# Differential attention in a two-block transformer kernel: other steps for the quarters of the output projection, and another first guess for the head norms

## The chip, the cores and the metric

The kernel runs on 1 core of one Trainium2 chip. Its metric is the device time of an execution in microseconds (us). The time before is the median of 3 runs: 1373.63 us (1370.37 to 1374.38).

## The reference, cut to what matters

The program computes two transformer layers (latent attention, then differential attention, each with a convolutional feed-forward network) and a hybrid layer with a mixture of experts, for one sequence of 256 tokens of width 1024 in float32. The change touches the second layer's mixer:

```python
DIFF_HEADS = 8; HD = 64; S = 256; D = 1024

def diff_mixer(x, w_qkv, lam_p, subln_g, w_o, layer_idx):
    q, k, v = split(x @ w_qkv)            # 8 heads, two maps of 64 per head, values of 128
    sc = q @ k.T * scale - slope * |i - j|
    p = softmax(sc)
    a = p[:, 0] - lam * p[:, 1]
    o = a @ v                              # 128 features per head
    o = rms_norm(o, subln_g) * (1 - lam_init)   # over the 128 features of each head
    return o.reshape(s, 1024) @ w_o
```

`rms_norm(o)` is o * rsqrt(mean(o*o) + 1e-6) * g. The output projection is 1024 by 1024.

## The kernel before

The program is written out by hand, one instruction stream for each engine, with semaphores between them. TensorE multiplies in three passes for a float32 product: every weight piece of 128x2048 numbers is split by ScalarE into a high part (`high_of`, L1281) and by GpSimd into a low part (L611), and `product` (L649, L650, L651) issues high times high, high times low, low times high. At most four pieces are held as parts (`PARTS`), and `split(last)` on ScalarE makes the high parts in order up to piece `last`; each waits until TensorE is done with the piece four before it.

The differential attention is a pipeline over 11 steps, s = 0 to 10 (so the eighth step is s = 7 and the tenth is s = 9). TensorE does in step s (`attention`): the scores of head s (L748), then whatever `diff_beside(s)` puts beside, then the transposes of the probabilities of head s-2 (L761), then probabilities times values of head s-3 (L774). VectorE adds the bias and takes the maxima (L1816, L1823), later normalizes the probabilities of the head before (L1834 to L1850). ScalarE copies the transposed probabilities out of PSUM (L1318) and takes the exponentials (L1371).

Two heads share one PSUM bank for their outputs (bank 3 for all pairs). When the second head of a pair is done, ScalarE sums the squares of four 128x128 blocks (`head_out`, L1292) and makes a first guess of the reciprocal root (`guess`, L1306); VectorE refines it with one Newton step (`refined`, L1678, L1683, L1686) and writes the scaled outputs (`outputs_scaled`, L1976), which frees bank 3. TensorE's L774 of the next pair waits for that bank. TensorE then transposes the pair's outputs (`outputs_transposed`, L659, in steps 6, 8 and 10 and once behind the loop), ScalarE and VectorE write their high and low parts (L1323, L1707), and a quarter of the output projection can run: `square_out(.., n, 1)`, 24 matmuls of 128x512 for each of four quarters, into banks 4 to 7. The transposed probabilities and the transposed outputs share bank 2, so each waits until the other is moved out of it.

The quarters before stand in steps 8 and 10 and two behind the loop:

```python
elif s in (8, 10):
    moved(pe, G[f"diff_t{s // 2 - 4}"])
    square_out("diff_o", W["diff_wo"], X, s // 2 - 4, 1)
```

ScalarE's functions come from tables, and a load (ACT_TABLE_LOAD) stands in its stream wherever the compiler put one. `load_table(func)` (L1314) is a one-column activation written to have a table loaded early.

Of the kernel before, what the change touches and what calls it, by code (L numbers as in the profile page):

```python
# [31 lines left out]
ACT = mybir.ActivationFunctionType  # L32
AX = mybir.AxisListType.X

P = 128
# [73 lines left out]
def plan():  # L109


    G, A, BANK, TURN = {}, {}, [], []
# [68 lines left out]
    def diff_beside(s):  # L181
        if s in (6, 8, 10):
            groups(f"diff_t{s // 2 - 3}", 1, [2])
        if s in (0, 4):
            groups(f"diff_v{s // 4}", 2, [4, 5])
        elif s in (1, 3, 5):
            groups(f"diff_q{s}", 1, [6])
        elif s == 8:
            groups("diff_o", 4, [4, 5, 6, 7])

    attention("diff_att", diff_beside, ([0, 1, 7], 2, 3), paired=True)
# [21 lines left out]
    W, w = {}, 0  # L213
# [11 lines left out]
def build(nc, A, cst, out):  # L225
    G, A_, BANK, TURNS, W = plan()
    ctx = ExitStack()
    with ctx:
# [3 lines left out]
        def sem(name):  # L232
            return ctx.enter_context(nc.semaphore(name))
# [22 lines left out]
        eps_t = sb("eps_t", [P, 9])  # L256
# [67 lines left out]
        ss_o, rs_o = sb("ss_o", [P, 16]), sb("rs_o", [P, 16])  # L324
# [22 lines left out]
        down_squares = sem("down_squares")  # L347
        post_squares = sem("post_squares")
        neg_max, exped, probs = sem("neg_max"), sem("exped"), sem("probs")
        pair_squares = sem("pair_squares")  # L350
        o_ready, scored, diag_ready = sem("o_ready"), sem("scored"), sem("diag_ready")
        rectified, gate_scaled = sem("rectified"), sem("gate_scaled")
        lam_dots, lam_exps = sem("lam_dots"), sem("lam_exps")
# [18 lines left out]
        def moved(eng, g):  # L372
            eng.wait_ge(bank_moved[BANK[g]], TURNS[g] + 1)
# [255 lines left out]
        def _(pe):  # L629
# [98 lines left out]
            def square_out(name, p0, x, first=0, n=None):  # L728

                blocks = x[0].shape[1]  # L730
                by_token(G[name], p0 + first, x, [2] * (n or blocks // 2), [512, 512], lambda c, t: 2 * t + c,
                         2 * first, blocks)
# [61 lines left out]
            X = (xh, xl)  # L794
# [159 lines left out]
            def diff_beside(s):  # L954
                if s in (6, 8, 10):
                    outputs_transposed(s // 2 - 3)
                if s in (0, 2, 4, 6):
                    by_token(G[f"diff_v{s // 4}"], W["qkv"] + 5 + s, X, [4], [512], k_from=2 * (s % 4), k_all=KT)
                elif s in (1, 3, 5):
                    two_heads(G[f"diff_q{s}"], W["qkv"] + 5 + s)  # L960
                elif s in (8, 10):
                    moved(pe, G[f"diff_t{s // 2 - 4}"])
                    square_out("diff_o", W["diff_wo"], X, s // 2 - 4, 1)
                if s in (3, 7):
                    for t in range(NT):
                        moved(pe, G[f"diff_v{s // 4}"] + t)
# [306 lines left out]
        def _(act):  # L1273
# [9 lines left out]
            def split(last):  # L1283


                while ready[0] <= min(last, W["end"] - 1):
                    high_of(ready[0], WIDTH[ready[0]])
                    ready[0] += 1
# [15 lines left out]
            def guess(dst, sums, width):  # L1304

                act.activation(dst, sums, ACT.Abs_reciprocal_sqrt, bias=eps_t[:, 0:1],  # L1306
                               scale=1.0 / width).then_inc(guessed, 1)
# [3 lines left out]
            def load_table(func):  # L1311

                loads[0] += 1
                act.activation(eps_t[:, loads[0]:loads[0] + 1], eps_t[:, 0:1], func)  # L1314
# [41 lines left out]
            def attention(name, biased, output, between=None):  # L1356
                heads, maps = STAGES[name]
                sc, tr, ou = A_[name]
                for s in range(heads + 3):
                    c = s % 2  # L1360
                    if maps == 2:
                        between(s)
                        if 2 <= s < heads + 2:
                            g = tr[s - 2]
                            copy(g, pT[:, s % 2].rearrange("p k q -> p (k q)"), bank[BANK[g]][:, :])
                    if s < heads:
                        act.wait_ge(neg_max, heads_done[0] + s + 1)
                        for j in range(maps):
                            for t in range(NT):
                                held = bank[BANK[sc[s, j]]][:, t * S:t * S + S]  # L1370
                                ins = act.activation(held if j else prob(s, 0, maps, t),  # L1371
                                                     sc_sb[:, c, j, t, :] if biased else held, ACT.Exp,
                                                     bias=att[:, 1, c, j, t:t + 1], scale=-1.0,
                                                     accum_out=att[:, 2, c, j, t:t + 1])
                                if biased:
                                    ins.then_inc(exped, 1)
                                elif t == NT - 1:
                                    ins.then_inc(bank_moved[BANK[sc[s, 0]]], 1)
                    if between and maps == 1:
                        between(s)  # L1380
                    if s == heads and name == "mla_att":
                        load_table(ACT.Abs_reciprocal_sqrt)
                    if maps == 1 and 2 <= s < heads + 2:
                        g = tr[s - 2]
                        copy(g, pT[:, s % 2].rearrange("p k q -> p (k q)"), bank[BANK[g]][:, :])
                    if s >= 3:
                        output(ou[s - 3], s - 3, bank[BANK[ou[s - 3]]])
                heads_done[0] += heads
# [123 lines left out]
            def diff_beside(s):  # L1512
                if s in (6, 8, 10):
                    outputs_high(s // 2 - 3)
                split(min(W["qkv"] + s + 8, W["diff_wo"] + (s + 2) // 2 - 2 if s > 6 else W["ffn1"]))
                if s in (1, 3, 5):
                    two_heads(G[f"diff_q{s}"], QKV[5 + s])
                elif s in (2, 6):
                    for t in range(NT):
                        g = G[f"diff_v{s // 4}"] + t  # L1520
                        copy(g, vtok[:, t, 512 * (s // 4):512 * (s // 4) + 512], bank[BANK[g]][:, :])

            def head_out(g, hd, b):

                if hd % 2:
                    full(act, g)
                    for x in range(4):
                        at = 2 * (hd - 1) + x
                        squares(ss_o[:, at:at + 1], b[:, P * x:P * x + P], score[:, x // 2, P * (x % 2):P * (x % 2) + P],
                                pair_squares)  # L1530
                    act.wait_ge(pair_squares, 2 * (hd + 1))
                    guess(rs_o[:, 2 * hd - 2:2 * hd + 2], ss_o[:, 2 * hd - 2:2 * hd + 2], P)

            attention("diff_att", True, head_out, diff_beside)
            split(W["diff_wo"] + 5)
            outputs_high(3)
            out_sums(group_banks(G["diff_o"]))
# [766 lines left out]
```

## Time and profile before

| | |
|---|---|
| median of 3 runs | 1373.63 us (1370.37 to 1374.38) |
| profiled execution | 1370.21 us, its span 1368.4 us |
| mean granted TensorE clock | 0.987 of full |
| busy | PE 1288.6 us (94%), ACT 543.3, POOL 568.4, DVE 510.7 |
| differential attention, from the first scores to the last quarter | about 360 to 464 us of the span |

Each row of a timeline below is one instruction or a run of like ones: its start and length in us, the engine, the line, what it writes and reads, how often, and in brackets the idle time of the engine before it and what released it. PE is TensorE's matmul, DVE VectorE, ACT ScalarE, POOL GpSimd, SP SyncE, which issues the DMAs. A granted clock of 1.00 is 2.4 GHz, of 0.50 is 1.2 GHz.

### The profile page before, as it was taken

Reading aid. Unit: us, or ns where it says so; the run is one execution under the profiler, and the core shown is the slowest. Engines: PE = TensorE matmul, PEld = TensorE weight load, DVE = VectorE, ACT = ScalarE, POOL = GpSimd, SP = SyncE. Lnnn points to the kernel's source line nnn. Section 1 sums busy time; section 2 is a strip of 40 time slices with the busy share of each in tenths; the row PEclk is TensorE's granted clock in tenths of the full one; section 3 lists DMA queues with packets and bytes.
Section 4 is the critical chain, followed back from the end, with each engine's and each line's share of the span. In section 5 each row is a group of like instructions: output and inputs, shape, how many; then the busy total and the mean of one; then the engine's idle time right before and its main releaser. Section 6 shows DMA issues by size and latency. Waiting matters only on the chain.

```text
span 1368.4 us, 20038 instructions
## 1 busy us (share of the span) xinstructions
PE 1288.6 (94%) x7971; PEld 962.0 (70%) x7971; DVE 510.7 (37%) x1307; ACT 543.3 (40%) x844; POOL 568.4 (42%) x132
## 2 busy tenths in 40 slices
PE   6999999999996899999999799999999999999996
PEld 5867899998985799999877688864444444454442
DVE  2333544445265444444657264341112111121112
ACT  4544655556475355555544465331111111111112
POOL 5532688885952278888568655400000000000000
PEclk9999999999998999999999999999999999999998
DMA  8633466654633266665456343599999999999994
GB/s 265 202 90 92 148 200 198 194 187 152 216 124 92 62 182 188 190 196 175 132 176 200 123 132 131 191 422 428 428 428 428 428 428 429 429 429 429 428 428 173
DMA packets 154821, 341.22 MB, mean 249 GB/s; under 512 B 8473, under 2 KB 119418, under 8 KB 142202
## 3 DMA queue, kind: packets, MB, share of 16 engines
q1 hardware_dynamic: 154746, 340.18, 67.2%
q8 instruction: 53, 0.87, 0.3%
q14 instruction: 22, 0.18, 0.0%
HBM read 339.10 MB, written 1.05 MB: 249 GB/s over the span
## 4 chain that ended last, share of the span: by engine, by line
PE 73%; DMA 15%; DVE 5%; ACT 3%; POOL 2%; issue 1%; SPq 0%; ACTq 0%; DVEq 0%
PE bank L649 16%; PE bank L651 16%; PE bank L650 16%; DMA ring<-in_w 10%; PE bank L1211 10%; PE bank L1237 5%; DMA xspare<-in_w 4%; PE bank L1163 2%; PE bank L748 2%; POOL parts L611 2%; PE bank L659 1%; PE bank L1193 1%; ACT parts L1281 1%; PE bank L774 1%; PE bank L1097 1%
## 5 line engine op out<-in xcount | busy, mean ns | idle before, releaser
L611 POOL TENSOR_TENSOR parts<-raw,parts 128x2048 fp32r<-128x2048 f32 (+4 forms) x128 | 568.2, 4464 | 313.8 <-ACT parts L1281 313.8
L649 PE MATMUL bank<-xh,parts 128*128 128x256 f32 x1032 | 290.0, 281 | 12.1 <-ACT room L1318 5.9
L650 PE MATMUL bank<-xl,parts 128*128 128x256 f32 x1032 | 287.6, 279 | 0.0
L651 PE MATMUL bank<-xh,parts 128*128 128x256 f32 x1032 | 287.6, 279 | 0.0
L1281 ACT ACTIVATE parts<-raw 128x2048 fp32r<-128x2048 f32 (+4 forms) x128 | 235.9, 1853 | 33.3 <-PE bank L649 18.3
L1211 PE MATMUL bank<-ring,room 128*64 128x512 f32 x768 | 226.2, 594 | 8.9 <-DMA ring<-in_w 6.1
L649 PEld LDWEIGHTS bank<-xh,parts 128*128 128x128 f32 x1032 | 196.0, 190 | 18.8 <-issue 10.6
L650 PEld LDWEIGHTS bank<-xl,parts 128*128 128x128 f32 x1032 | 196.2, 190 | 0.8
L651 PEld LDWEIGHTS bank<-xh,parts 128*128 128x128 f32 x1032 | 196.1, 190 | 0.0
L1211 PEld LDWEIGHTS bank<-ring,room 128*64 128x64 f32 x768 | 73.3, 137 | 112.8 <-issue 112.8
L649 PE MATMUL bank<-parts,xh 128*128 128x512 f32 (+5 forms) x304 | 114.4, 376 | 8.3 <-DVE room L1795 2.7
L1237 PE MATMUL bank<-ring,room 128*64 128x512 f32 x384 | 113.3, 595 | 0.7 <-ACT room L1637 0.7
L651 PE MATMUL bank<-parts,xl 128*128 128x512 f32 (+5 forms) x304 | 112.0, 368 | 0.0
L650 PE MATMUL bank<-parts,xh 128*128 128x512 f32 (+5 forms) x304 | 111.7, 368 | 0.0
L1637 ACT ACTIVATE room<-bank 128x512 f32<-128x512 f32 x16 | 9.6, 597 | 193.6 <-PE bank L1222 193.6
L651 PE MATMUL bank<-parts,hl 128*128 128x512 f32 x192 | 75.6, 394 | 0.0
L649 PE MATMUL bank<-parts,hh 128*128 128x512 f32 x192 | 74.6, 389 | 0.8 <-POOL parts L611 0.8
L650 PE MATMUL bank<-parts,hh 128*128 128x512 f32 x192 | 75.3, 392 | 0.0
L1458 ACT ACTIVATE room<-bank,room 128x256 f32<-128x256 f32 x64 | 32.7, 561 | 102.2 <-PE bank L651 101.0
L649 PEld LDWEIGHTS bank<-parts,xh 128*128 128x128 f32 x304 | 58.3, 192 | 20.4 <-issue 4.6
L1318 ACT ACTIVATE room<-bank 128x512 f32<-128x512 f32 (+1 forms) x75 | 41.1, 581 | 77.8 <-PE bank L659 35.2
L1237 PEld LDWEIGHTS bank<-ring,room 128*64 128x64 f32 x384 | 34.5, 137 | 50.2 <-issue 48.0
(253 smaller groups left out, 1802.3 us busy)
## 6 DMA issues: line engine op xcount, KB each, us to landing
ring<-in_w SPq DMA_DIRECT2D x71, 2048.0 KB, 23.1
raw<-in_ffn_w_up SPq DMA_DIRECT2D x88, 512.0 KB, 5.0
room<-in_w SPq DMA_DIRECT2D x12, 2048.0 KB, 20.2
raw<-in_ffn_w_down SPq DMA_DIRECT2D x44, 512.0 KB, 4.0
xspare<-in_w SPq DMA_DIRECT2D x11, 2048.0 KB, 26.6
raw<-in_w_in SPq DMA_DIRECT2D x40, 512.0 KB, 4.5
raw<-in_diff_w_qkv SPq DMA_DIRECT2D x24, 512.0 KB, 4.6
raw<-in_mla_w_o SPq DMA_DIRECT2D x8, 512.0 KB, 4.1
```

Of the source, the lines that this page charges most:

```text
L611: pool.tensor_tensor(low[:, p % PARTS, 0:n], raw[:, p % RING, 0:n], high[:, p % PARTS, 0:n], ALU.subtract).then_inc(low_ready, 1)
L649: first = pe.matmul(out_, a[0], b[0], start=start, stop=False)
L650: pe.matmul(out_, a[0], b[1], start=False, stop=False)
L651: return first, pe.matmul(out_, a[1], b[0], start=False, stop=stop)
L659: ins = pe.transpose(b[0:cols, at:at + rows], src, ident[0:rows, 0:rows])
L748: ins = pe.matmul(b[:, t * S:t * S + S], qs[n][:, t * P:t * P + P], ks[n], start=n == 0, stop=n == len(qs) - 1)
L1163: ins = pe.matmul(bank[2 + k // 4][:, P * (k % 4):P * (k % 4) + P], xn[:, t, P * k:P * k + P], Sel[:, t].rearrange("p e c -> p (e c)"), st ...
L1211: ins = pe.matmul(bank[x][CAP * e:CAP * e + CAP, :], XgT[:, k, CAP * e:CAP * e + CAP], rows_of(j, x, e, k, EF), start=k == 0, stop=k == KT ...
L1237: ins = pe.matmul(bank[1 + hf][CAP * e:CAP * e + CAP, :], hidT[:, k, CAP * e:CAP * e + CAP], rows_of(j, 2, e, k, D)[:, 512 * hf:512 * hf + ...
L1281: act.activation(high[:, p % PARTS, 0:n], raw[:, p % RING, 0:n], ACT.Copy).then_inc(high_ready, 1)
L1318: act.activation(dst, src, func, scale=scale).then_inc(bank_moved[BANK[g]], 1)
L1458: act.activation(fbuf[b][a], bank[b][:, a * S:a * S + S], ACT.Identity, bias=par(3, a), scale=par(1, a)).then_inc(centre, 1)
```

## The change

The first quarter of the output projection goes from step 8 to step 7, the second from step 10 to step 9; the third and fourth stay behind the loop. ScalarE's `split` takes the pieces of that projection one step earlier. The guess of the head norms is no longer one Abs_reciprocal_sqrt but a logarithm and an exponential: exp(-0.5 * ln(mean + eps)), the second waiting on a semaphore (`logged`) of the first. Behind the loop, `load_table` names Abs_reciprocal_sqrt for the norms that follow.

```diff
@@ def plan
         elif s in (1, 3, 5):
             groups(f"diff_q{s}", 1, [6])
-        elif s == 8:
+        elif s == 7:
             groups("diff_o", 4, [4, 5, 6, 7])
@@ def _(pe)
-                elif s in (8, 10):
-                    moved(pe, G[f"diff_t{s // 2 - 4}"])
-                    square_out("diff_o", W["diff_wo"], X, s // 2 - 4, 1)
+                elif s in (7, 9):
+                    moved(pe, G[f"diff_t{(s - 7) // 2}"])
+                    square_out("diff_o", W["diff_wo"], X, (s - 7) // 2, 1)
@@ def _(act)
-                split(min(W["qkv"] + s + 8, W["diff_wo"] + (s + 2) // 2 - 2 if s > 6 else W["ffn1"]))
+                split(min(W["qkv"] + s + 8, W["diff_wo"] + (3 if s < 9 else 4)))
...
-                    guess(rs_o[:, 2 * hd - 2:2 * hd + 2], ss_o[:, 2 * hd - 2:2 * hd + 2], P)
+                    r = rs_o[:, 2 * hd - 2:2 * hd + 2]
+                    act.activation(r, ss_o[:, 2 * hd - 2:2 * hd + 2], ACT.Ln, bias=eps_t[:, 0:1],
+                                   scale=1.0 / P).then_inc(logged, 1)
+                    act.wait_ge(logged, hd // 2 + 1)
+                    act.activation(r, r, ACT.Exp, scale=-0.5).then_inc(guessed, 1)
 
             attention("diff_att", True, head_out, diff_beside)
+            load_table(ACT.Abs_reciprocal_sqrt)
             split(W["diff_wo"] + 5)
```

On TensorE, in step 7, the piece of the difference between the two programs in which the first quarter ends and its old place begins (L649 to L651 are the quarter's products, L761 the transposed probabilities of head 5, L774 the values of head 4, L659 the transposed outputs of heads 2 and 3):

```order
+L651 MATMUL bank<-parts,xl 128x512
 L761 MATMUL bank<-cs,xn 128x128 x4
 L774 MATMUL bank<-room 128x128 x4
 L659 MATMUL bank<-cs,room 128x128 x4
-L649 MATMUL bank<-parts,xh 128x512
-L650 MATMUL bank<-parts,xh 128x512
-L651 MATMUL bank<-parts,xl 128x512
```

The 24 matmuls now stand ahead of L761 of head 5 and no longer behind L659; the second quarter moves in the same way, to a place ahead of L761 of head 7.

On ScalarE, in steps 6 to 9, behind the squares (L1292) of heads 2 and 3 and then of heads 4 and 5 (L1533 is the logarithm, L1536 the exponential of the changed program; L1306 was the guess):

```order
-L1306 ACT_TABLE_LOAD
-L1306 ACTIVATE rs_o<-ss_o,eps_t 128x4
-L1318 ACTIVATE room<-bank 128x512
-L1371 ACT_TABLE_LOAD
+L1533 ACT_TABLE_LOAD
+L1533 ACTIVATE rs_o<-ss_o,eps_t 128x4
+L1536 ACT_TABLE_LOAD
+L1536 ACTIVATE rs_o<-rs_o 128x4
+L1281 ACTIVATE parts<-raw 128x2048
+L1318 ACTIVATE room<-bank 128x512
 L1371 ACTIVATE xn,att<-room,att 128x256 x2
```

A table load stands ahead of the logarithm and another ahead of the exponential; the load ahead of the softmax's exponentials (L1371) is gone, and a weight piece (L1281) is split ahead of the copy of the transposed probabilities (L1318).

Behind the squares of the last pair, heads 6 and 7:

```order
 L1292 ACTIVATE score,ss_o<-bank 128x128 x4
-L1306 ACTIVATE rs_o<-ss_o,eps_t 128x4
+L1533 ACT_TABLE_LOAD
+L1533 ACTIVATE rs_o<-ss_o,eps_t 128x4
+L1536 ACT_TABLE_LOAD
+L1536 ACTIVATE rs_o<-rs_o 128x4
+L1314 ACT_TABLE_LOAD
+L1314 ACTIVATE eps_t<-eps_t 128x1
 L1281 ACTIVATE parts<-raw 128x2048
```

Where one guess without a load stood, there are now three loads and three activations, ahead of the split of the next weight piece.

## Rows read from the trace of the kernel before

**Rows 1.** The page: the chain by engine, and GB/s in 40 slices of the span.

```profile
PE 73%; DMA 15%; DVE 5%; ACT 3%; POOL 2%; issue 1%; SPq 0%; ACTq 0%; DVEq 0%
GB/s 265 202 90 92 148 200 198 194 187 152 216 124 92 62 182 188 190 196 175 132 176 200 123 132 131 191 422 428 428 428 428 428 428 429 429 429 429 428 428 173
```

**Rows 2.** PE's waits over the span: us in total, times, longest us.

```profile
PE bank L774 <- DVE room L1976: 13.4, 3, 7.1
```

**Rows 3.** Timeline of PE, steps 7 to 10 and behind the loop.

```profile
417.95 0.66 PE L761 MATMUL bank<-cs,xn 128*128 128x128 f32 x4
425.70 2.05 PE L774 MATMUL bank<-room 128*128 128x128 f32 x8 [7.10 <-DVE room L1976]
...
434.06 0.60 PE L761 MATMUL bank<-cs,xn 128*128 128x128 f32 x4
434.49 1.06 PE L774 MATMUL bank<-room 128*128 128x128 f32 x8
...
440.74 2.04 PE L774 MATMUL bank<-room 128*128 128x128 f32 x8 [4.68 <-DVE room L1976]
442.58 1.06 PE L659 MATMUL bank<-cs,room 128*128 128x128 f32 x4
...
450.85 0.48 PE L649 MATMUL bank<-parts,xh 128*128 128x512 f32 x1
...
456.45 0.60 PE L659 MATMUL bank<-cs,room 128*128 128x128 f32 x4
458.62 0.51 PE L649 MATMUL bank<-parts,xh 128*128 128x512 f32 x1 [1.56 <-DVE xl L1707]
```

**Rows 4.** Timeline of ACT, steps 6 to 10 and behind the loop.

```profile
419.74 1.28 ACT L1306 ACT_TABLE_LOAD   x1
...
421.23 0.58 ACT L1318 ACTIVATE room<-bank 128x512 f32<-128x512 f32 x1
...
423.12 0.51 ACT L1371 ACTIVATE xn<-room,att 128x256 f32<-128x256 f32 x1
...
425.01 0.19 ACT L1371 ACTIVATION_READ_ACCUMULATOR bank<-room,att 128x1 f32 x1
...
435.58 0.28 ACT L1292 ACTIVATE score<-bank 128x128 f32<-128x128 f32 x1 [0.30 <-PE bank L774]
...
436.74 1.28 ACT L1306 ACT_TABLE_LOAD   x1
438.04 0.30 ACT L1306 ACTIVATE rs_o<-ss_o,eps_t 128x4 f32<-128x4 f32 x1
...
452.51 1.90 ACT L1281 ACTIVATE parts<-raw 128x2048 fp32r<-128x2048 f32 x1
457.09 0.69 ACT L1323 ACTIVATE xh<-bank,st 128x512 fp32r<-128x512 f32 x1 [2.68 <-PE bank L659]
```

**Rows 5.** Timeline of DVE over the same steps.

```profile
423.40 0.82 DVE L1683 TENSOR_SCALAR st<-rs_o,st 128x1 f32<-128x1 f32 x4
...
425.66 0.17 DVE L1834 RECIPROCAL att<-att 128x4 f32<-128x4 f32 x1
...
427.95 0.15 DVE L1850 COPY att<-att 128x1 f32<-128x1 f32 x1
...
438.44 0.82 DVE L1683 TENSOR_SCALAR st<-rs_o,st 128x1 f32<-128x1 f32 x4 [1.35 <-ACT rs_o L1306]
...
457.81 0.75 DVE L1707 SCALAR_TENSOR_TENSOR xl<-bank,st,xh 128x512 fp32r<-128x512 f32 x1 [2.75 <-ACT xh L1323]
```

**Rows 6.** Stretches: length, busy us (instructions) of PE, PEld, DVE, ACT, POOL, granted clock, DMA share, GB/s.

```profile
428.00:430.00 2.00, 2.00 (x10) 1.74 (x9) 0.74 (x2) 1.36 (x2) 0.00 (x0) 0.82 0.00 0
445.00:446.00 1.00, 1.00 (x4) 0.77 (x4) 0.15 (x1) 1.00 (x1) 0.00 (x0) 0.60 0.00 0
488.00:490.00 2.00, 0.33 (x2) 0.33 (x3) 0.98 (x3) 1.99 (x5) 2.00 (x2) 1.00 0.00 0
490.00:492.00 2.00, 2.00 (x12) 2.00 (x11) 1.93 (x6) 1.70 (x1) 2.00 (x1) 0.54 0.45 135
```

More of the change, by code:

```diff
@@ L349, in build @@
         neg_max, exped, probs = sem("neg_max"), sem("exped"), sem("probs")
-        pair_squares = sem("pair_squares")
+        pair_squares, logged = sem("pair_squares"), sem("logged")
         o_ready, scored, diag_ready = sem("o_ready"), sem("scored"), sem("diag_ready")
```

## The prediction

> **What bounds the kernel now.** I read the chain that ended last first: three quarters of it is TensorE, and DMA has most of the rest [rows 1]. The DMA share belongs to the last third: GB/s stand at 428 from the twenty-eighth slice on, while the slices around the differential attention (the eleventh to fourteenth) move 62 to 216 [rows 1]. So ahead of the experts a microsecond counts where TensorE waits for it, and as the experts' weights are requested only when the ring's slots have been left by the work before, a gain in the second layer should move their stream as a whole. Next come TensorE's waits. The longest in total inside the two layers is the one in question: the values of a pair's first head (L774) wait three times for VectorE's scaling of the pair before (L1976), 13.4 us [rows 2]. The timeline shows where: 7.10 us ahead of 425.70, in step 7, 4.68 us ahead of 440.74, in step 9 [rows 3]; the remaining 1.6 us are in step 5. Steps 7 and 9 have no work beside, while steps 8 and 10 carry a quarter of the projection. ScalarE's and VectorE's timelines then tell what ends these waits: squares, a table load of 1.28 us, the guess of 0.30 us, the Newton step, the scaling [rows 4, 5].
>
> A quarter costs 456.45 - 450.85 = 5.60 us at the full clock [rows 3].
>
> **The sum, in the order of the program.** Times are on the axis of the profiled execution.
>
> *Step 4, first pair.* The guess takes a second load and a second activation here, but the load ahead of the next softmax goes: 0.3 us more on ScalarE. The guess itself comes 1.28 + 0.30 + 0.02 = 1.60 us later. VectorE is busy with head 4 until later than that; I set 0.
>
> *Step 7.* TensorE is free for the first quarter at 417.95, where L761 of head 5 stood [rows 3]. The inputs are there: the pair's high and low parts are made in step 6, and the banks are left by then (bank 7 still holds a score of head 7, but VectorE reads that first, and the fourth group comes 4.2 us into the quarter). The quarter ends at 423.55, L761 at 424.15. L774 stays at 425.70 if VectorE is not held up by the new guess. That one starts from the load at 419.74: 1.28 + 0.30 + 1.28 + 0.30 and three gaps of 0.02 make 422.96, and VectorE asks for it at 423.40 [rows 4, 5]. So the longer guess is covered here by 0.44 us of VectorE's own work on head 6.
>
> Queued behind that guess on ScalarE are now a split of 1.90 us, the copy of 0.58, and the four exponentials of head 7, 425.01 + 0.19 - 423.12 = 2.08 [rows 4]: done at 427.3 (neighbours overlap by 0.1) where it was 425.2. This is the late one next. VectorE's normalization of head 7 takes 427.95 + 0.15 - 425.66 = 2.44 us [rows 5] and stands ahead of the low part of the transposed pair (L1707, 0.75): 430.45. Until then bank 2 is taken, so L761 of head 6 starts at 430.50. Before, with the quarter in front, it started at 434.06 [rows 3]: **3.56 us gained**.
>
> *Steps 8 and 9.* From L761 of head 6 the chain runs through L774 and the squares to the guess; that has 1.60 us more, and VectorE did wait for it (1.35 us at 438.44 [rows 5]), so nothing covers it. L774 of head 6 goes from 440.74 to 440.74 - 3.56 + 1.60 = 438.78. The second quarter lies beside: 430.50 + 0.43 + 1.06 + 5.60 + 0.60 = 438.2, inside by 0.6.
>
> *Step 10 and behind.* Values of head 6, transposes, values of head 7: 1.06 + 0.60 + 1.06, less overlaps of 0.2, 441.3. Squares 436.74 - 435.58 = 1.16, then load, logarithm, load, exponential, 3.2; then the table for the later norms, 1.6, and the last split, 1.90: 449.1. The last pair's high part (0.69) and low part (0.75) follow: 450.5. The third quarter needs only the pair transposed in step 10 and runs beside all this, about 441.9 to 447.5. The fourth then starts at 450.5, before it was 458.62 [rows 3]: **8.1 us gained** so far. The order of SP's DMAs and of GpSimd's subtractions is unchanged; the pieces of this projection and of the next network become free earlier, so no load comes later.
>
> *The clock.* Between 424.0 and 430.5 TensorE would have only L774 and L659, about 1.5 us of work. After both waits of before the clock was at half: L774 took 2.04 and 2.05 us against 1.06, the four transposes 1.06 against 0.60 [rows 3]; it was full again 3 us after work began (0.82 on average in 428 to 430) and 5 us after it the second time (0.60 in 445 to 446) [rows 6]. A shorter pause was enough as well: in 488 to 490 PE worked for 0.33 us of 2.00, and at 490 to 492 the granted clock is 0.54 [rows 6], though the pause of 1.56 us ahead of 458.62 cost nothing [rows 3]. The pause to come, 3.2 us behind one of 1.6, is nearest to the ones that did. I take it that the clock falls there once: L761 and L774 of heads 6 and 5 run at half, 0.46 + 0.98 = 1.44 us on the chain. The rest of the slow stretch falls on the second quarter, whose 0.6 us of room grow by those 1.44. **Net gain 8.1 - 1.44 = 6.6 us.**
>
> The one price that no row shows is a table load right behind an activation of four columns. The nearest rows: a load takes 1.28 and the activation behind it starts 0.02 later (436.74 + 1.28, then 438.04) [rows 4]. Below, it could hide under nothing, since ScalarE runs in order; above, the later load could wait for the result to be written. I take 0.02.
>
> The Trainium skill (ScalarE: Activation LUTs, What ACT_TABLE_LOAD costs) says that a switch of tables costs 1283 ns for the load and about 1380 ns for a drain, 2.66 us in all. The 1.28 agrees with the rows; the drain does not show in them. Charged to the four loads of rival 4, it would turn the 6.6 into 1.1.
>
> **Rivals.**
>
> 1. *The clock does not fall* (for: 1.5 us of work splits the pause in two; against: the fall at 490). Gain 8.1: 1365.5 us.
>
> 2. *It falls a second time*, ahead of the fourth quarter, where 447.5 to 450.5 holds only four transposes. For: the fall at 490 behind a pause of under 2 us. Against: the pause of 1.56 at the same place did nothing. A stretch of 3 to 5 us at half over the fourth quarter costs about 2: gain 4.6, 1369.0 us.
>
> 3. *The logarithm and the exponential share a table*, so that the loads vanish. Against: the compiled program has two loads in each of the four guesses. If they cost nothing, the loads' 2.6 us leave each guess; the quarters on TensorE then set the pace, and the fourth starts near 450.7 even with the slow clock: gain 7.9, 1365.7 us. The Trainium skill (ScalarE: Activation LUTs, Table sets: the hidden batching unit) states this rule: a logarithm and then an exponential need one load, since one set has both. By that rule this rival, but the compiled order speaks against it.
>
> 4. *A load behind a short activation waits for it.* Four such loads lie on the chain (one each in steps 6, 8 and 10, and the one for the later norms). Each microsecond of such a wait costs 4; from 1.65 on the gain is gone. Taking 1.28 again for each, 5.1: gain 1.5, 1372.1 us. For: no row of before excludes it. Against: the loads there start at once behind longer activations.
>
> 5. *Slower: the clock stays at half from the pause in step 8 through the second, third and fourth quarters*, because work there now comes in pieces with pauses between. Place: 430 to 465. Price: 5.60 us more for each quarter at half, 16.8, less 6.6: 10.2 slower, 1383.8 us. It decides once more than some 13 us of matmul time has been run at half. Against: the clock came back within 3 and 5 us both times.
>
> 6. *The gain is not passed on*: something later, such as the experts' stream, starts at its old time. Against: every slot is released by work behind the second layer. 1373.6 us.
>
> **How the numbers follow.** Forecast 0.47, rivals in order 0.12, 0.22, 0.04, 0.05, 0.05, 0.05. The profiled execution took 1370.2 us, 3.4 less than the median of the runs; the gain does not depend on that. 1370.2 - 6.6 = 1363.6 on its own axis, and on the median 1373.6 - 6.6 = **1367.0 us**. The range goes from 1362.5 (rivals 1 and 3, 1365.5, and the 3 us by which the quickest run lies below the median) to 1371.5 (rival 2, and half of what rival 4 would take); it leaves out 5 and 6 and most of 4. About 0.3%, 4.1 us, can be told from no change. Faster by more: the forecast, rivals 1 and 3 and over half of 2, 0.76; slower by more: 0.05; the same: 0.19.
>
> **What would show it.** Right: L774 of head 4 still near 425.7 behind a filled step 7; L761 of head 6 near 430.5 and waiting for VectorE's L1707, behind the exponentials of head 7; two loads of 1.28 in each guess; the fourth quarter 6 to 8 us earlier and waiting for ScalarE's split. Wrong: an idle gap of over 0.1 us between logarithm and load (rival 4), a clock below 1.00 in the third or fourth quarter (2 or 5), a start of the experts' stream that has not moved (6).

## The result, and the profile after the change

| | before | after |
|---|---|---|
| median of the runs | 1372.22 us (1370.37 to 1375.31, 8 runs) | 1362.03 us (1360.58 to 1369.42, 8 runs) |
| profiled execution | 1370.21 us, span 1368.4 | 1361.37 us, span 1359.6 |
| mean granted TensorE clock | 0.987 | 0.992 |

The ratio is 0.9927, 95% interval 0.9906 to 0.9948: faster, by 10.2 us of the two medians where 6.6 were forecast. Against the 1373.63 of before the forecast was a ratio of 0.9952, just outside that interval, and 1362.03 lies 0.5 us under the range of 1362.5 to 1371.5.

The page of the changed kernel: the span, the busy time of each engine and the chain that ended last by engine. TensorE still has the largest part of the chain; as before [rows 1], the experts' stream gives the DMA part.

```profile
span 1359.6 us, 20047 instructions
...
PE 1285.8 (95%) x7971; PEld 958.3 (70%) x7971; DVE 510.5 (38%) x1307; ACT 549.0 (40%) x853; POOL 568.2 (42%) x132
...
PE 72%; DMA 15%; DVE 5%; ACT 4%; POOL 2%; issue 2%; SPq 0%; ACTq 0%; DVEq 0%
```

TensorE's timeline through the stretch, from the scores of head 7 to L678, a run of 32 unused products (`keep_clock`) that both kernels issue behind the fourth quarter:

```profile
416.23 1.14 PE L748 MATMUL bank<-room 64*128 64x256 f32 x8
417.30 0.50 PE L649 MATMUL bank<-parts,xh 128*128 128x512 f32 x1
...
425.05 1.13 PE L774 MATMUL bank<-room 128*128 128x128 f32 x8 [1.53 <-DVE room L1981]
...
429.72 0.63 PE L761 MATMUL bank<-cs,xn 128*128 128x128 f32 x4 [3.11 <-DVE xl L1712]
430.19 1.73 PE L774 MATMUL bank<-room 128*128 128x128 f32 x8
...
438.63 1.13 PE L774 MATMUL bank<-room 128*128 128x128 f32 x8
...
441.77 0.51 PE L649 MATMUL bank<-parts,xh 128*128 128x512 f32 x1 [0.67 <-DVE xl L1712]
...
447.91 0.65 PE L659 MATMUL bank<-cs,room 128*128 128x128 f32 x4 [0.35 <-DVE st L1985]
450.13 0.50 PE L649 MATMUL bank<-parts,xh 128*128 128x512 f32 x1 [1.56 <-DVE xl L1712]
...
457.32 7.44 PE L678 MATMUL bank<-xh 128*128 128x512 f32 x32
```

The first quarter now stands at 417.30, where 7.10 us of waiting stood [rows 3]; of that wait 1.53 is left. In front of head 6's transposes (L761) 3.11 us are new, and L774 behind it is slow (1.73 where the full clock takes 1.06). The fourth quarter starts at 450.13 instead of 458.62. In what follows **the stretch** is L748 of head 7 to L678: 47.36 us before (416.88 to 464.24), 41.09 now. The rows of before at its two ends, and at the experts' first product (L1163):

```profile
416.88 1.14 PE L748 MATMUL bank<-room 64*128 64x256 f32 x8
...
464.24 7.44 PE L678 MATMUL bank<-xh 128*128 128x512 f32 x32
...
901.40 3.81 PE L1163 MATMUL bank<-room,xn 128*128 128x128 f32 x32 [1.52 <-DVE room L2192]
```

ScalarE's timeline at the guess of heads 2 and 3 and behind it, and at the end of the stage:

```profile
419.08 1.28 ACT L1533 ACT_TABLE_LOAD   x1
420.37 0.30 ACT L1533 ACTIVATE rs_o<-ss_o,eps_t 128x4 f32<-128x4 f32 x1
420.69 1.28 ACT L1536 ACT_TABLE_LOAD   x1
421.98 0.21 ACT L1536 ACTIVATE rs_o<-rs_o 128x4 f32<-128x4 f32 x1
422.09 1.90 ACT L1281 ACTIVATE parts<-raw 128x2048 fp32r<-128x2048 f32 x1
423.90 0.58 ACT L1318 ACTIVATE room<-bank 128x512 f32<-128x512 f32 x1
424.37 0.50 ACT L1371 ACTIVATE xn<-room,att 128x256 f32<-128x256 f32 x1
...
446.82 1.90 ACT L1281 ACTIVATE parts<-raw 128x2048 fp32r<-128x2048 f32 x1
448.63 0.66 ACT L1323 ACTIVATE xh<-bank,st 128x512 fp32r<-128x512 f32 x1
```

The two loads are there, each 1.28, and the second starts 0.02 after the logarithm ends. The split and the copy hold head 7's exponentials (L1371) until 424.37.

VectorE's timeline: the Newton step of heads 2 and 3, the normalization of head 7, the low part of the transposed pair, and the Newton step of heads 4 and 5.

```profile
422.75 0.82 DVE L1688 TENSOR_SCALAR st<-rs_o,st 128x1 f32<-128x1 f32 x4
...
426.47 0.18 DVE L1839 RECIPROCAL att<-att 128x4 f32<-128x4 f32 x1 [1.38 <-ACT bank L1371]
...
428.83 0.74 DVE L1712 SCALAR_TENSOR_TENSOR xl<-bank,st,xh 128x512 fp32r<-128x512 f32 x1
...
436.33 0.82 DVE L1688 TENSOR_SCALAR st<-rs_o,st 128x1 f32<-128x1 f32 x4 [2.86 <-ACT rs_o L1536]
```

The first Newton step has no wait: its guess is covered, as it was before [rows 5]. The normalization of head 7 waits 1.38 us for the late exponentials, and L1712, which frees bank 2 for L761, ends at 429.57. At the second guess VectorE waits 2.86 us where it waited 1.35 [rows 5].

The clock, in windows of 2 us (length, TensorE's busy time and count, granted clock, DMA share, GB/s): there are two falls, one as head 6's transposes and the values behind them run, and one in the first products of the fourth quarter. From 434 to 450 it is 1.00.

```profile
428.00:430.00 2.00, 0.28 (x3) 1.00 0.07 19
430.00:432.00 2.00, 2.00 (x13) 0.60 1.03 308
...
450.00:452.00 2.00, 1.87 (x6) 0.72 0.00 0
452.00:454.00 2.00, 2.00 (x7) 0.50 0.00 0
```

So the stretch gained 47.36 - 41.09 = 6.27 us, and the span 8.8. The experiments ask which half of the change did it, what the clock took, and where the other 2.5 us came from.

### The profile page after: what moved, and what is told of

Its sections match the earlier page's. It is cut to its first block, busy times and chain, and to the rows that moved or that the text cites. A ratio compares the mean times of both kernels' runs of the same rounds, so it can differ in the third digit from the quotient of the medians.

```text
span 1359.6 us, 20047 instructions
## 1 busy us (share of the span) xinstructions
PE 1285.8 (95%) x7971; PEld 958.3 (70%) x7971; DVE 510.5 (38%) x1307; ACT 549.0 (40%) x853; POOL 568.2 (42%) x132
## 4 chain that ended last, share of the span: by engine, by line
PE 72%; DMA 15%; DVE 5%; ACT 4%; POOL 2%; issue 2%; SPq 0%; ACTq 0%; DVEq 0%
PE bank L649 16%; PE bank L651 15%; PE bank L650 15%; DMA ring<-in_w 10%; PE bank L1211 10%; PE bank L1237 5%; DMA xspare<-in_w 4%; PE bank L1163 2%; PE bank L748 2%; POOL parts L611 2%; PE bank L659 1%; ACT parts L1281 1%; PE bank L1193 1%; PE bank L1097 1%; PE bank L782 1%
## 5 line engine op out<-in xcount | busy, mean ns | idle before, releaser
L649 PE MATMUL bank<-xh,parts 128*128 128x256 f32 x1032 | 289.0, 280 | 12.1 <-ACT room L1318 5.9
L651 PE MATMUL bank<-xh,parts 128*128 128x256 f32 x1032 | 286.6, 278 | 0.0
L1281 ACT ACTIVATE parts<-raw 128x2048 fp32r<-128x2048 f32 (+4 forms) x128 | 235.9, 1853 | 33.1 <-PE bank L649 18.0
L649 PEld LDWEIGHTS bank<-xh,parts 128*128 128x128 f32 x1032 | 194.5, 189 | 18.9 <-issue 10.6
L651 PEld LDWEIGHTS bank<-xh,parts 128*128 128x128 f32 x1032 | 194.6, 189 | 0.0
L649 PE MATMUL bank<-parts,xh 128*128 128x512 f32 (+5 forms) x304 | 114.6, 377 | 9.6 <-POOL parts L611 2.8
L651 PE MATMUL bank<-parts,xl 128*128 128x512 f32 (+5 forms) x304 | 112.0, 368 | 0.0
L651 PE MATMUL bank<-parts,hl 128*128 128x512 f32 x192 | 75.6, 394 | 0.0
L649 PE MATMUL bank<-parts,hh 128*128 128x512 f32 x192 | 74.6, 389 | 0.8 <-POOL parts L611 0.8
L649 PEld LDWEIGHTS bank<-parts,xh 128*128 128x128 f32 x304 | 57.9, 190 | 22.4 <-issue 4.9
L1318 ACT ACTIVATE room<-bank 128x512 f32<-128x512 f32 (+1 forms) x75 | 41.1, 581 | 77.3 <-PE bank L659 35.2
```

The lines of the kernel that those rows point to most:

```text
L649: first = pe.matmul(out_, a[0], b[0], start=start, stop=False)
L651: return first, pe.matmul(out_, a[1], b[0], start=False, stop=stop)
L1281: act.activation(high[:, p % PARTS, 0:n], raw[:, p % RING, 0:n], ACT.Copy).then_inc(high_ready, 1)
L1318: act.activation(dst, src, func, scale=scale).then_inc(bank_moved[BANK[g]], 1)
```

## The experiments

The time of a kernel is cut into four by starts on TensorE: up to L748 of head 7 (front), the stretch, from L678 to the first product of the experts (L1163 of before), and from there to the end of the span. Each row is the one profiled execution of that kernel. The runs were made in four sets, not all on one chip, each with runs of before beside it; a ratio compares within its set, a median of one set with that of another only roughly.

| kernel | front | stretch | L678 to experts | experts to end | median of the runs |
|---|---|---|---|---|---|
| before | 416.9 | 47.36 | 437.2 | 467.0 | 1372.2 to 1374.6 in four sets |
| after | 416.2 | 41.09 | 435.6 | 466.7 | 1362.03 |
| e1 moves only | 418.4 | 41.29 | 435.3 | 466.8 | 1366.72 |
| e2 guess only | 416.4 | 53.56 | 438.9 | 466.8 | 1380.92 |
| e3 change again | 416.3 | 40.01 | 441.8 | 466.8 | 1366.65 |
| e4 shared set | 416.9 | 38.62 | 437.7 | 470.2 | 1364.69 |
| e5 exponentials first | 418.7 | 37.40 | 441.4 | 466.8 | 1359.78 |
| e6 clock kept | 416.7 | 38.85 | 437.0 | 466.8 | 1363.11 |
| e7 before, clock kept | 418.3 | 43.51 | 441.6 | 466.8 | 1367.21 |
| e8 combined | 416.3 | 35.88 | 439.7 | 466.9 | 1360.48 |
| e9 change, third time | 418.1 | 40.00 | 439.5 | 466.8 | 1363.24 |
| e10 set and exponentials | 418.9 | 35.87 | 437.1 | 467.0 | 1360.97 |

### Half of the change at a time (e1, e2), and the whole again (e3)

e1 keeps the guess of before and moves the quarters and the splits; e2 is the reverse.

```diff
# e1, against the change
-                    r = rs_o[:, 2 * hd - 2:2 * hd + 2]
-                    act.activation(r, ss_o[:, 2 * hd - 2:2 * hd + 2], ACT.Ln, bias=eps_t[:, 0:1],
-                                   scale=1.0 / P).then_inc(logged, 1)
-                    act.wait_ge(logged, hd // 2 + 1)
-                    act.activation(r, r, ACT.Exp, scale=-0.5).then_inc(guessed, 1)
+                    guess(rs_o[:, 2 * hd - 2:2 * hd + 2], ss_o[:, 2 * hd - 2:2 * hd + 2], P)
...
-            load_table(ACT.Abs_reciprocal_sqrt)
# e2, against the change
-                elif s in (7, 9):
-                    moved(pe, G[f"diff_t{(s - 7) // 2}"])
+                elif s in (8, 10):
+                    moved(pe, G[f"diff_t{s // 2 - 4}"])
...
```

> Only the quarters move; the guess stays Abs_reciprocal_sqrt. Theory A (the moves are the gain, the logarithm costs a little): in the stretch from the scores of head 7 to the clock-keeping matmuls behind the fourth quarter (47.4 us before, 41.1 with the whole change) the guess of heads 4 and 5 comes 1.6 us earlier than with the whole change, but the second quarter then ends later than that guess, so L774 of head 6 gains nothing; behind the loop the guess and the table for the later norms are 3.2 us shorter, and the third quarter covers all but 0.9 of that. Stretch 40 to 41 us, whole kernel 0 to 1 us below the whole change. Rival B (the logarithm is what helps): stretch over 43, kernel some 3 us above the whole change.

> Only the guess changes; the quarters stay in steps 8 and 10. Theory A: two loads where one stood, and nothing beside them in step 9: L774 of head 6 waits 1.6 us longer, and behind the loop two loads, the table for the later norms and the last split put the high part of the last pair some 1.7 us later. Stretch about 50.5 us instead of 47.4, kernel 3 us slower than before. Rival B (the logarithm helps): stretch below 47, kernel faster than before.

> The whole change, unaltered, for a second profile. Theory A (the stretch gives 6 to 7 us, and the rest of the 10 us between the medians is the clock elsewhere, which falls or not from execution to execution): stretch 40 to 43 us, and falls of the granted clock outside the stretch in other places than in the first profile; kernel 6 to 10 us faster than before. Rival C (the stretch of before usually costs more than in its one profile): stretch of the change about 41 again, and the second profile of before over 49.

e1: ratio 0.9947 (0.9926 to 0.9967), stretch 41.29. e2: 1.0050 (1.0029 to 1.0071), stretch 53.56. e3: 0.9937 (0.9914 to 0.9960), stretch 40.01. TensorE's timeline of e1 at the same place:

```profile
432.97 1.09 PE L761 MATMUL bank<-cs,xn 128*128 128x128 f32 x4 [4.21 <-DVE xl L1707]
...
454.05 0.50 PE L649 MATMUL bank<-parts,xh 128*128 128x512 f32 x1 [1.57 <-DVE xl L1707]
```

With the old guess the wait for bank 2 is longer by 1.10 (4.21 against 3.11), since a table load for head 7's exponentials comes behind the copy in e1, and the clock behind that wait is low from 432 to 440 (0.56, 0.50, 0.50 and 0.73 in windows of 2 us). TensorE's timeline of e2:

```profile
442.61 2.04 PE L774 MATMUL bank<-room 128*128 128x128 f32 x8 [6.20 <-DVE room L1981]
...
461.70 0.79 PE L649 MATMUL bank<-parts,xh 128*128 128x512 f32 x1 [1.56 <-DVE xl L1712]
...
469.99 7.46 PE L678 MATMUL bank<-xh 128*128 128x512 f32 x32
```

Without a quarter in front of it, head 6's L774 waits 6.20 us where before waited 4.68 [rows 3]: the 1.52 more of the second load and activation. The last guess pays it again, and a third fall of the clock makes the fourth quarter 469.99 - 461.70 = 8.29 long instead of 5.62. So the moves carry the gain; the guess by itself costs 6.2 us of the stretch, 2.7 of them in that third fall, which one profile cannot tie to it. Next to the moves it is worth 0.2 to 1.3 of the stretch, which the medians do not show (e1 and e3 both 1366.7). Theory A of e1 missed by 0.3 us; that of e2 had the direction, but not the size (50.5 and 3 us slower; it is 53.56 and 7.4). Rival C of e3 asked for a second profile of before. None was taken, so whether its stretch usually costs more than 47.36 was not seen.

### The loads (e4), the order on ScalarE (e5)

e4 loads the one table set that has both the logarithm and the exponential ahead of the stage. e5 puts head 7's exponentials ahead of the copy and the split, with four buffers for the probabilities of the first map instead of two, so that they find one free.

```diff
# e4, against the change
+            act.preload_act_table_set("natural_log_exp_and_others")
# e5, against the change
-            return pr_sb[:, (maps * hd + j) % 4, t * S + k0:t * S + k0 + n]
+            return pr_sb[:, hd % 4, t * S + k0:t * S + k0 + n]
...
-                    if maps == 2:
+                    first = maps == 2 and s == 7
+                    if maps == 2 and not first:
                         between(s)
...
+                    if first:
+                        g = tr[s - 2]
+                        copy(g, pT[:, s % 2].rearrange("p k q -> p (k q)"), bank[BANK[g]][:, :])
+                        between(s)
```

> The whole change, and one table set that holds both the exponential and the logarithm is loaded ahead of the second layer's attention, so that no load is left in the eleven steps. Theory A: the guess ends 0.6 us behind the squares instead of 3.2; the second quarter then sets when L774 of head 6 can start (1.3 us earlier than with the change), the fourth quarter starts about 2 us earlier. Stretch 39 us, kernel 2 us below the whole change. Rival D (loads are hidden anyway): stretch 41, the same time as the change.

> The whole change, with ScalarE's order of step 7 altered: the exponentials of head 7 stand ahead of the copy of head 5's transposed probabilities and of the split of a weight piece (the probabilities of the heads then need four buffers, of which two lay unused). Theory A (in step 8 the late one is ScalarE's queue behind the longer guess): VectorE normalizes head 7 as early as in the kernel before, L761 of head 6 starts 1.5 us earlier than with the change, the pause of TensorE in step 8 shrinks from 3.1 to about 1.6 us, and the stretch from the scores of head 7 to the clock-keeping matmuls becomes 38 to 39.5 us (change: 41.1 and 40.0). Rival: something else releases L761, the pause stays 3.1 us and the stretch 40 to 41.

e4: 1364.69 (ratio 0.9928, 0.9901 to 0.9955), no load in the guesses and softmaxes, stretch 38.62. Rival 3 is thus a possible program but not the one that was compiled. The rule of the Trainium skill behind it (ScalarE: Activation LUTs, Table sets: the hidden batching unit) came true only where the set was loaded explicitly: left to the compiler, each guess has its two loads of 1.28 us.

e5: 1359.78 (0.9899, 0.9873 to 0.9924), stretch 37.40, 0.6 under what its theory gave. TensorE's timeline of e5 at head 6:

```profile
430.76 0.63 PE L761 MATMUL bank<-cs,xn 128*128 128x128 f32 x4 [1.65 <-DVE xl L1717]
431.23 1.06 PE L774 MATMUL bank<-room 128*128 128x128 f32 x8
```

The wait for bank 2 is 1.65 instead of 3.11, and the clock does not fall behind it (L774 1.06 instead of 1.73 and 1.92). That confirms the step of the prediction that named the queue on ScalarE (split, copy, exponentials) as what is late next.

### The clock (e6, e7)

e6 puts unused matmuls into the two pauses of the change, e7 into the two of before. Their products go to banks that nobody reads.

```diff
# e6, against the change
+                if s == 8:
+                    moved(pe, A_["diff_att"][0][6, 1])
+                    keep_clock(12, bank[1])
...
+            keep_clock(6, bank[1])
# e7, against before
+                    if by_tokens and s == 7:
+                        moved(pe, G["diff_t0"])
+                        moved(pe, G["diff_q5"])
+                        keep_clock(28, bank[6])
+                    if by_tokens and s == 9:
+                        moved(pe, sc[6, 1])
+                        keep_clock(18, bank[1])
```

> The whole change, with 12 matmuls of 512 columns into an unused bank in TensorE's pause of step 8 and 6 ahead of the fourth quarter; their results are not used. Theory A (the slow clock costs the chain 1.4 us in step 8, and 1.6 ahead of the fourth quarter where it falls there): the granted clock stays at 1.00 through the stretch, L774 of head 5 takes 1.06 us, stretch 39 us. Rival (the slow clock is covered by the second quarter's room): stretch 40 us, the time of the change.

> The kernel before, with 28 unused matmuls in TensorE's pause of step 7 and 18 in that of step 9. It prices the slow clock in the kernel before. Theory A: the values and transposes behind each pause run at full clock (1.4 us each), and the first matmuls of the quarter behind them (0.6 and 1.2 us): stretch 42.5 to 44 us instead of 47.4, so that of the 6 to 7 us which the change gives in the stretch about 4 are clock and 3 are waiting. Rival: the pauses alone count, stretch 46 us or more.

e6: 1363.11 (0.9927, 0.9903 to 0.9951), stretch 38.85. e7: 1367.21 (0.9949, 0.9929 to 0.9969), stretch 43.51. The granted clock of e6 in the same windows:

```profile
430.00:432.00 2.00, 1.78 (x14) 1.00 0.79 229
...
450.00:452.00 2.00, 2.00 (x9) 1.00 0.00 0
```

And TensorE's timeline of e7, where both waits of before are filled:

```profile
427.09 1.13 PE L781 MATMUL bank<-room 128*128 128x128 f32 x8 [0.71 <-DVE room L1983]
...
440.69 1.13 PE L781 MATMUL bank<-room 128*128 128x128 f32 x8 [0.58 <-DVE room L1983]
```

In both the clock is 1.00 in every window from 414 to 472. So the stretch takes 43.51 and 38.85 at the full clock, and the new order, moves and guess together, is worth 4.66 us. Of the 47.36 in before's profile, 3.85 was the clock; of the change's 41.09, 2.24, and of e3's 40.01, 1.16. The change thus gained 6.27 or 7.35 = 4.66 of order + 1.61 or 2.69 of clock, where the expectation of e7 had about 3 and 4.

The ratio of e7 says more than its stretch: 0.9949 is 7.0 us (4.3 to 9.8) for two filled pauses that took 3.85 out of the one profiled stretch. Between e6 and e7, which both keep the clock and were run in one set, the medians differ by 4.1 us and the stretches by 4.66: there nothing is left over, as far as six and seven runs can tell.

### Versions that combine them (e8, e10), and the change a third time (e9)

e8 has the shared set, the exponentials first, and 6 unused products in each pause; e10 is e8 without unused products; e9 is the change.

```diff
# e8, against e10
+                if s == 8:
+                    moved(pe, A_["diff_att"][0][6, 1])
+                    keep_clock(6, bank[1])
...
+            keep_clock(6, bank[1])
```

> Shared table set, exponentials of head 7 first, and 6 unused matmuls in each of the two pauses, all on top of the change. Theory A: L761 of head 6 starts at about 12.0 us behind the scores of head 7 (change 13.5), L774 of head 6 is then set by the second quarter, the fourth quarter starts some 3 us earlier than with the change. Stretch 36 to 37 us, kernel 4 to 5 us faster than the change. Rival (each of the three covers the same time): stretch 38.5, as with the shared set alone.

> The kernel with the whole change, timed a third time, to tell the size of the gain in the median from its spread. Theory (the stretch from the scores of head 7 to the end of the fourth quarter gives 6.3 to 7.4 us, and the rest is the same code with a spread of its own): the profile's stretch takes 40.0 to 41.1 us again, from the first product of the expert stage (L1163) to the end it takes 466.8 us as in the other profiles, and the median stands 6 to 8 us under that of before, at 1365 to 1367.5. Rival (the change also gains outside the stretch, some 10 us in all): the median is at most 1363, and the part between the fourth quarter and L1163 takes 435.6 us as in the first profile of the change, where before took 437.2.

> The change, with the shared set of ScalarE's tables loaded once ahead and the exponentials of head 7 ahead of the copy and the split, and no unused product: the fastest version so far without the products that kept the clock. Theory (the pauses in steps 8 and behind the last values are then so short that the clock doesn't fall, and the unused products only cover them): the stretch takes 35.5 to 36.5 us, where the version with unused products took 35.9, and the median lies at 1359 to 1362. Rival (the pause ahead of the fourth quarter still lets the clock fall, as in the first profile of the change): the fourth quarter takes 7.2 us instead of 5.6, the stretch 37.5, and the median 1361.5 to 1363.

e8: 1360.48 (0.9901, 0.9881 to 0.9921). e10: 1360.97 (0.9912, 0.9887 to 0.9938). Their stretches are 35.88 and 35.87, 4.1 to 5.2 less than the change, and in e10 the clock is 1.00 in every window from 426 to 464: with the pauses cut, the unused products add nothing. TensorE's timeline of e10:

```profile
430.94 0.63 PE L761 MATMUL bank<-cs,xn 128*128 128x128 f32 x4 [1.65 <-DVE xl L1718]
431.41 1.06 PE L774 MATMUL bank<-room 128*128 128x128 f32 x8
...
449.16 0.50 PE L649 MATMUL bank<-parts,xh 128*128 128x512 f32 x1 [1.56 <-DVE xl L1718]
...
454.77 7.44 PE L678 MATMUL bank<-xh 128*128 128x512 f32 x32
```

The stretch of e10 is as its theory had it. The medians of e5, e8 and e10 (1359.8 to 1361.0) can't be told apart; all three beat before, with ratios of 0.990 to 0.991. Their stretches are shorter than the change's and their medians 1 to 7 us lower, but e10 and e9, the only pair run in one set, differ by 2.3 us where the runs of each spread over 5.6 and 7.5: in the median a gain on the change is not shown.

e9: 1363.24 (1360.25 to 1367.7, 6 runs), ratio 0.9919 (0.9892 to 0.9947), stretch 40.00. Neither expectation held as a whole: the stretch and the experts' part are those of the theory (40.00, 466.8), the middle part is 439.5 and so not the rival's 435.6, but the median lies under the theory's 1365 to 1367.5.

## Where the rest of the gain came from

The same program, run again, spends different times outside the stretch. In the three profiles of the change the part from L678 to the experts took 435.6, 441.8 and 439.5 us; in that of before 437.2. Three things in the profiles go into that.

First, falls of the clock at other pauses. Windows of e3 behind 700 show more of them than the other two profiles of the change:

```profile
700.00:800.00 100.00, 90.18 (x518) 76.13 (x516) 54.60 (x138) 48.99 (x73) 60.88 (x14) 0.93 0.48 153
800.00:900.00 100.00, 96.40 (x677) 84.33 (x676) 46.60 (x138) 48.98 (x90) 40.73 (x9) 0.97 0.51 194
```

(the columns ahead of the clock are the busy times of PE, weight loads, VectorE, ScalarE and GpSimd). Those two have 0.97 and 1.00 there. The router's product shows the price of one such fall, in e3:

```profile
887.92 3.47 PE L1140 MATMUL bank<-wr,room 128*128 128x36 f32 x16
898.14 3.81 PE L1163 MATMUL bank<-room,xn 128*128 128x128 f32 x32 [1.52 <-DVE room L2197]
```

and in the first profile of the change, without it:

```profile
885.21 1.93 PE L1140 MATMUL bank<-wr,room 128*128 128x36 f32 x16
892.91 3.81 PE L1163 MATMUL bank<-room,xn 128*128 128x128 f32 x32 [1.52 <-DVE room L2197]
```

From one start to the next it is 10.22 against 7.70 us: 2.5 us on the chain, for identical code.

Second, the fall behind the pause at 490 of before [rows 6] did not come in any of the three profiles of the change, though the pause itself is not shorter there (2.14 us in front of that product in the first of them, 1.91 before). It came in e4, e6 and e10, which hold the change, and not in e7, which does not: it is not tied to either kernel.

Third, the products of 256 columns of the next network. The groups of lines of TensorE over that network, in the first profile of the change and in e9's, both at clock 1.00:

```profile
L650 PE MATMUL bank<-xl,parts 128*128 128x256 f32 x320 | 88.4, 276 | 0.0
```

```profile
L650 PE MATMUL bank<-xl,parts 128*128 128x256 f32 x320 | 89.9, 281 | 0.0
```

Five ns more for each of 960 products: 4.8 us by their lengths. From L678 to the first wait for VectorE in the network's second half it took 204.8 and 209.0 us. e5 and e8 are like e9, e1, e3 and e7 like the first.

From the experts' first product to the end it is 466.7 to 467.0 in all profiles but e4's, in which the clock falls at that product (its 32 take 5.44 us instead of 3.81). In the others what is gained ahead of the experts is passed on whole.

Over the runs, 23 of the change in three sets have a median of 1364.8 and a median granted clock of 0.992; the 47 of before in the sets of e3, e5 and e9 have 1374.1 and 0.986. Within each kernel the quick runs are those with the high clock (before from 1368.2 at 0.990 to 1380.6 at 0.980). A part of the clock's rise is the stretch: over 400 to 470 its mean is 0.90 before and 0.95 and 0.98 in the first two profiles of the change, which is 3.5 and 5.6 us more at the full clock, 0.003 and 0.004 of the span. The remaining 0.002 to 0.003 would be falls that the two profiles do not hold.

Two accounts of these are left. Either the clock falls less often outside the stretch once the change is in, for which no reason was found; or before's stretch usually costs more than in its one profile, which is of a quick execution (1370.21). For the second speaks e7, and that the gain by the ratio is larger than that of the stretch against before's 47.36 in ten of the eleven other rows of the table, by 0.6 to 3.9 us. Neither is shown.

## Why the prediction was right or wrong

**What bounds the kernel, and step 7.** Right. The first quarter fills the pause, L774 of head 4 came at 425.05 with the axis 0.65 earlier there (416.23 against 416.88), so at 425.70 on before's axis, as written. The guess is covered.

**The next late thing.** Right: L761 of head 6, forecast 430.50, came at 429.72 (430.37 on before's axis) and waits for the low part behind head 7's exponentials. e5 moved those and took 1.46 us off that wait.

**Steps 8 and 9.** The chain is right, the clock's part of it too large: L774 of head 6 was forecast at 438.78, with the 1.44 us of slow clock at 440.22, and stands at 438.63 (439.28 on before's axis; 439.77 in e3). In the first profile it waits for nothing but the second quarter in front of it, which the sum had put inside by 0.6. e2 measured the second load and activation at 1.52 (6.20 - 4.68) where 1.60 was taken.

**Step 10 and behind.** The fourth quarter was forecast 8.1 us earlier, less 1.44 for the clock. From L748 it came after 33.90 us where it was 41.74: 7.84 less. In e3 it is 34.40, 7.34 less; with the clock kept (e6) 33.24, 8.50 less. So the sum without the clock was 0.4 too small, and the first fall took 0.66 and 1.16 of the 1.44.

**The clock.** The one fall in step 8 is in all three profiles of the change. Rival 2, a second fall in front of the fourth quarter, came in one of the three: that quarter took 457.32 - 450.13 = 7.19 us against 5.61 in e3, 1.6 us, where 2 had been priced. The stretch gained 6.27 with it and 7.35 and 7.36 without it, around the 6.6 of the sum. That 6.27 lies so near is luck in part: a fall that the sum left out makes up for the 0.4 and 0.8 by which its terms were off.

**Rivals.** 1 did not happen; with the clock kept (e6) the stretch gains 47.36 - 38.85 = 8.5, where 8.1 were priced. 3 is refuted for this program, and e4 shows it for another, whose stretch gained 8.7 where 7.9 were priced. 4 is refuted: 0.02 us between logarithm and load. 5 is refuted: the third quarter ran at the full clock. 6 is refuted: the requests of the experts' stream that began at 882.44 now begin at 873.95, and the first product of the experts moved from 901.40 to 892.91.

**The step that failed** is the last one, from the sum to the median: "the gain does not depend on that", and a range whose low edge had only the cases of the stretch and the spread of three runs behind it. It took everything outside the stretch, and the distance from the profiled execution to the median, as the same in both kernels. Of the 10.2 us between the medians, 6.27 are the stretch. 2.5 are code that the change does not touch, in these two profiles (front 0.65, L678 to the experts 1.57, the rest 0.3). 1.3 come from the profiled execution of before being one of its quick ones, 2.0 us under its median, where that of the change lies 0.7 under its own. In e9 the same code outside the stretch is 3.3 us slower than in before's profile, in e3 3.9.

The medians of the change were 1362.0, 1366.7 and 1363.2, with ratios of 0.9927, 0.9937 and 0.9919; two of the three lie inside the range, and the three together put the gain at 9 to 10 us, more than the sum. As ratios to the 1373.63 that it was put on, the range goes from 0.9919 to 0.9985 and holds 0.9927: the 0.5 us of the miss are less than the 1.4 by which before's own median fell from three runs to eight. So the mechanism was right, and the size was too small: by 0.7 in the stretch without the second fall, since the clock's term of 1.44 measured 1.16 or less and the 8.1 measured 8.5, and by some 2 us that no term of the sum held. Where these 2 us lie stays open.

## What to carry to other kernels

Work that is ready and waits for a later step belongs into the pause that stands ahead of it, and then the thing to look for is the engine queue whose next job the moved work now delays: here exponentials behind a split, worth 1.5 us of wait and one fall of the clock. An edit that lengthens a chain (the second load, 1.5 us) is to be judged beside the edit that gives it cover: alone it cost 0.5%, beside the moves nothing. Where the clock falls behind some of the short pauses and not behind others, the price of a change should be put on the stretch in the trace, and the range on the median should have the spread of the untouched code in it.

## What the runs showed of the hardware

- Behind the same pause of the same code the granted clock halved in one execution and not in another: the fourth quarter behind its short pieces (pauses of 0.35 and 1.56 us, 0.65 us of work between) ran at 0.72 and 0.50 in one profile of the change and at 1.00 in two; the router's product took 1.93 or 3.47 us.
- One such fall cost 0.7 to 2.7 us here (0.66 and 1.16 in step 8; the fourth quarter 7.19 or 8.29 against 5.61), and with unused products in the pauses there was none (e6, e7).
- The logarithm and the exponential had a load of 1.28 us each in front of them until the set that holds both was loaded explicitly; then there was none (e4, e10). In e10's timeline of ScalarE logarithm and exponential stand 0.03 us apart:

```profile
421.77 0.30 ACT L1539 ACTIVATE rs_o<-ss_o,eps_t 128x4 f32<-128x4 f32 x1
422.10 0.21 ACT L1542 ACTIVATE rs_o<-rs_o 128x4 f32<-128x4 f32 x1
```

- Products of 256 columns took 276 ns in one execution and 281 in another at the same granted clock. What sets that is open.
